# The router's product of a small MoE decoder step, written to two column tiles of TensorE

## The chip, the cores and the metric

The kernel runs on one core of one Trainium2 chip. The metric is the device time of one execution in microseconds, the median of three runs. TensorE multiplies: a matmul holds a stationary operand (here 128 rows by up to 128 columns, put there by a weight load) and streams a moving operand past it, and the result lands in a bank of PSUM, one partition for each stationary column. ScalarE (ACT), VectorE (DVE) and GpSimd (POOL) do the rest, and SyncE (SP) issues most of the DMAs. Each engine runs its own list of instructions in order, and they wait for each other through semaphores.

## The reference

One step of a one-layer decoder for 512 prompt tokens and 8 sample tokens, model width 1024: a mixing layer, cross-attention to a memory, and a mixture of experts with 64 experts, of which each token takes 8. All is float32. What the change touches is the start of the last part:

```python
def route(h, w_r, bias):
    scores = jax.nn.sigmoid(h.astype(jnp.float32) @ w_r.astype(jnp.float32))   # (T, 1024) @ (1024, 64)
    biased = scores + bias.astype(jnp.float32)
    ...

def moe_ffn(x, g, w_r, bias, w_gate, w_up, w_down, s_gate, s_up, s_down):
    h = rms_norm(x, g).reshape(B * S, D)
    eidx, gw = route(h, w_r, bias)
    y = routed_experts(h, eidx, gw, w_gate, w_up, w_down)
    y = y + (jax.nn.silu(h @ s_gate) * (h @ s_up)) @ s_down
```

## The kernel before, in words

Activations lie transposed: the model width on the 128 partitions in KD = 8 tiles of k, the 520 tokens (NT) along the free axis. A matmul of 520 tokens doesn't fit in one PSUM bank of 512 float32, so products go in two halves of HALF = 260 tokens, one for each bank of a pair. There are three pairs (six banks) for products, and `pS`, a further two, for the sums of squares and the slots of the experts.

The order in which TensorE makes its products is written out by hand in `product_order` (L195). `Products` (L84) gives each product a pair, or one bank where the entry has a third field 1, in turn, and lets TensorE wait until the product that had the place before was taken by the engine named in its entry. `made` counts the products made; other engines and SP's queue wait for such counts.

The stretch in question:

- The output projection of the attention, products `x2` 0 to 7 (L188, called from `into_residual`, L1781), with weights split into two parts. VectorE adds each to the residual `xT` (L1307). ScalarE squares it (L822) and writes `h3`, the residual times the norm's gain (L1023), by tiles of k.
- After the eighth product TensorE makes the first half of the router's product, k = 0 to 3 (`router`, L1882 to L1891, product `rt`). The stationary operand is `rw[:, k, :]`, 128x64, and the moving operand a half of `h3[:, k, :]`. Both halves of the tokens write to partitions 0 to 63, one to each bank of a pair.
- Then the sums of squares: 2 matmuls at L1660 (each instruction leaves two records or more in float32) and those of L1663, each of one moving column. ScalarE takes the root (L819).
- Then the router's second half, k = 4 to 7.
- Then the residual goes back to rows: `xR` 0 to 4 (L1896), eight transposes for a tile of tokens. After tile 0 five transposes (L1908) turn the logits `logT`, which ScalarE copied out of PSUM (L1027), into rows (product `rtT`). ScalarE copies `xR` 0 (L1030), loads the sigmoid's table and makes the scores from `rtT` (L1036). The copies of the other tiles follow. POOL stores the rows of x (L739).
- `nb3` spreads the inverse roots over the partitions, `hR` 0 to 4 bring the normed rows to ScalarE (L1042), from where SP stores them (L610). VectorE chooses the experts (L1450 to L1491).
- The shared expert's gate and up products `sg`, `su` (L1648), with the count of the tokens for each expert between (`pos`, L1927 and L1929). VectorE scales the gate (L1496, which waits for SP's stores of the rows) and multiplies (L1501), and cuts the gate weights into bfloat16 parts (L1509).
- Then the loop over blocks of 96 slots (four to a turn): gather the rows (L755), transpose (L1966), gate and up (L1979, L1988, L1995), down (L2013), and add the rows to the result in HBM (L771). The shared down product (L1939) is spread over the first blocks. SP loads the first experts' weights as soon as `x2` 7 is made (L599, L602 to L606), and each later one when the product that used its room is made (L621 to L630).

Of the kernel before, what the change touches and what calls it, by code (L numbers as in the profile page):

```python
# [16 lines left out]
ACT, ALU, AX = mybir.ActivationFunctionType, mybir.AluOpType, mybir.AxisListType  # L17

P = 128
# [2 lines left out]
SEQ, DEC = 512, 8  # L22
NT = SEQ + DEC
HALF = NT // 2
TT = SEQ // P
TILES = [(t * P, P) for t in range(TT)] + [(SEQ, DEC)]
NTT = len(TILES)
# [7 lines left out]
NE, NG, EG, TOPG = 64, 8, 8, 4  # L35
# [159 lines left out]
def product_order():  # L195
    o = [(("xT", t), "dve") for t in range(NTT)] + [("par", "dve"), ("nb1", "dve"), ("sta", "dve")]
    o += [(("z", m), "act") for m in (4, 5, 6, 7, 8, 9, 10, 11)]
    for i in range(KP):
        o += [(("r", i), "act"), (("i", i), "act")]
    o += [(("mT", q), "act") for q in range(2)]  # L200
    o += [(("z", m), "act") for m in range(4)] + [("st", "act")]
    o += [(("K", t), "act") for t in range(MT)] + [(("yp", g), "act") for g in range(KP)] + [(("V", 0), "act"), (("KT", 0), "act")]
    o += [("nbp", "dve"), (("KT", 1), "act"), (("V", 1), "act"), ("nbr", "dve"), ("hl", "act")]
    o += [(("x1", m), "dve") for m in range(KD)]
    for m in range(KD):
        if m >= 2 and m % 2 == 0:
            o.append((("qs", m // 2 - 1), "act", 1))
        o.append((("q", m), "act"))
    o.append((("qs", HEADS - 1), "act", 1))
    for n in range(len(STEPS) + BEHIND):  # L210
        if n < len(STEPS):
            o.append((("s", *STEPS[n]), "act", 1))
        if n == 14:
            o.append(("smx", "dve", 1))
        if n == 15:
            o.append(("smb", "dve", 1))
        if n == 17:
            o.append(("ssm", "dve", 1))
        if n >= BEHIND:
            h, t = STEPS[n - BEHIND]  # L220
            o.append((("pT", h, t), "act", 1))
            if h and t % 2:
                o.append((("o", h - 1, t // 2), "act", 1))
    o += [(("o", HEADS - 1, 0), "act", 1), (("o", HEADS - 1, 1), "act", 1)]
    o += [("oS", "act"), ("oST", "act", 1)]
    o += [(("x2", m), "dve") for m in range(KD)]
    o += [("rt", "act"), (("xR", 0), "act"), ("rtT", "act")]
    o += [(("xR", t), "act") for t in range(1, NTT)] + [("nb3", "act")]
    o += [(("hR", t), "act") for t in range(NTT)]
    o += [(("sg", 0), "dve", 2, 1), (("su", 0), "dve", 2, 2), ("pos", "dve", 2, 0), (("sg", 1), "dve", 2, 1)]  # L230
    o += [("tab", "dve", 2, 0), (("su", 1), "dve", 2, 2), (("sd", 0), "act", 2, 0), (("sd", 1), "act", 2, 2)]
    o += [(("sd", 2), "act", 2, 2), (("sd", 3), "act", 2, 2), (("sd", 4), "act", 2, 2)]
    return o


def trunk(nc, x_prompt, x_sample, state_pool, state_conv, state_h, cache_mem_k, cache_mem_v, mem_prompt, norm_mix,
# [5 lines left out]
    with ExitStack() as ctx:  # L242
# [45 lines left out]
        regL = sb("regL", [P, 14640])  # L288
        par = sb("par", [P, NROWS])
        ident = sb("ident", [P, P])  # L290
# [3 lines left out]
        def view(reg, at, *shape):  # L294
            n = 1
            for s in shape:
                n *= s
            v = reg[:, at:at + n]
            if len(shape) == 2:
                v = v.rearrange("p (a b) -> p a b", a=shape[0])  # L300
            elif len(shape) == 3:
                v = v.rearrange("p (a b c) -> p a b c", a=shape[0], b=shape[1])
            return v


        ssq, rs = small[:, 0:5], small[:, 5:10]
# [65 lines left out]
        rw = view(regC, 6144, KD, NE)  # L372
        sco = view(regC, 6656, NTT, NE)
# [5 lines left out]
        h3, rsb = view(regL, 0, KD, NT), xT[:, 0, :]  # L379
# [39 lines left out]
        swl = view(regL, 8816, RING)  # L419
        gath = [view(regL, 8824 + D * j, D) for j in range(PAIR)]  # L420
        hX = view(regL, 12024, KD - CUT_K, SLOTS)
        logT = view(regL, 13944, 2, HALF)
        sil = view(regL, 12920, FE)
        act = view(regL, 13176, FE)
        yX = [view(regL, 0 + D * j, D) for j in range(RING)]
# [9 lines left out]
        pair = [ctx.enter_context(nc.psum_tensor(f"pair{j}", [P, 2, 512], F32)) for j in range(3)]  # L435
        bank = [pair[j // 2][:, j % 2, :] for j in range(6)]
# [4 lines left out]
        J = Products(product_order(), made, {"act": act_took, "dve": dve_took})  # L441
# [369 lines left out]
        def _(a):  # L811
# [34 lines left out]
            for i in range(KP):  # L846
                Z.cut_hi(a, 2 * i + 3)
                Z.cut_hi(a, 2 * i + 4)
                p = J.wait_made(a, ("z", 4 + i))
                J.take(a.copy(halves(uR[:, i, CBUF:CBUF + NT]), pair[p][:, :, 0:HALF]), ("z", 4 + i))  # L850
            for i in range(KP):
                Z.cut_hi(a, 2 * (KP + i) + 3)
                Z.cut_hi(a, 2 * (KP + i) + 4)
                p = J.wait_made(a, ("z", 8 + i))
# [11 lines left out]
            for i in range(KP):  # L866
                for what, out, bias in (("r", rT, "gate_a_b"), ("i", iT, "gate_x_b")):
                    p = J.wait_made(a, (what, i))
# [4 lines left out]
            for q in range(2):  # L873
                p = J.wait_made(a, ("mT", q))
                for j in range(4):
                    k = 4 * q + j
                    cl = COL["norm_mem"] + k
                    ins = a.activation(mT[:, k, :], pair[p][:, j // 2, (j % 2) * NMEM:(j % 2 + 1) * NMEM], ACT.Copy,
                                       scale=par[:, cl:cl + 1])
                J.take(ins, ("mT", q))  # L880
            for g in range(KP):
                Z.cut_hi(a, 2 * (2 * KP + g) + 3)
                Z.cut_hi(a, 2 * (2 * KP + g) + 4)
                p = J.wait_made(a, ("z", g))
                J.take(a.copy(halves(uP[:, g, PBUF:PBUF + NT]), pair[p][:, :, 0:HALF]), ("z", g))

            p = J.wait_made(a, "st")
# [24 lines left out]
            for g in range(KP):  # L912
                p = J.wait_made(a, ("yp", g))
# [21 lines left out]
            p = J.wait_made(a, "hl")  # L935
# [22 lines left out]
            for m in range(KD):  # L958
# [6 lines left out]
                p = J.wait_made(a, ("q", m))  # L965
# [9 lines left out]
            for n in range(len(STEPS) + BEHIND):  # L975
                if n < len(STEPS):
                    q = J.wait_made(a, ("s", *STEPS[n]))
                    r = n % 4
                    a.wait_ge(att_max, n + 1)
                    if n >= 4:  # L980
                        a.wait_ge(made, J.no[("pT", *STEPS[n - 4])] + 1)
                    J.take(a.activation(pr[:, r, :], bank[q][:, 0:NMEM], ACT.Exp, bias=nmax[:, r:r + 1],
                                        scale=rs_scale[:, STEPS[n][1]:STEPS[n][1] + 1], accum_out=asum[:, r:r + 1]), ("s", *STEPS[n]))
# [7 lines left out]
                if n >= BEHIND:  # L991
                    h, t = STEPS[n - BEHIND]
                    q = J.wait_made(a, ("pT", h, t))
# [16 lines left out]
            p = J.wait_made(a, "oS")  # L1010
            J.take(a.copy(oSr[0:DEC, :].rearrange("p (h n) -> p h n", h=2), pair[p][0:DEC, :, :]), "oS")
            q = J.wait_made(a, "oST")
# [10 lines left out]
                a.activation(h3[:, m, :], xT[:, m, :], ACT.Copy, scale=par[:, cl:cl + 1]).then_inc(h3_made, 1)  # L1023
            rooted(D)

            p = J.wait_made(a, "rt")
            J.take(a.copy(logT[0:NE], pair[p][0:NE, :, 0:HALF]), "rt")  # L1027
            for t, (t0, n) in enumerate(TILES):
                p = J.wait_made(a, ("xR", t))
                J.take(a.copy(xrow[t][0:n, :].rearrange("p (h n) -> p h n", h=2), pair[p][0:n, :, :]), ("xR", t))  # L1030
                if t == 0:
                    a.wait_ge(inverse, c.n[id(root)])
                    p = J.wait_made(a, "rtT")
                    a.wait_ge(sco_ones, 1)
                    for u, (u0, w) in enumerate(TILES):
                        ins = a.activation(sco[0:w, u, :], pair[p][0:w, 0, u * NE:(u + 1) * NE], ACT.Sigmoid, scale=rs[0:w, u:u + 1])  # L1036
                    J.take(ins, "rtT")
            p = J.wait_made(a, "nb3")
            J.take(a.copy(halves(rsb), pair[p][:, :, 0:HALF]), "nb3")
            for t, (t0, n) in enumerate(TILES):  # L1040
                p = J.wait_made(a, ("hR", t))
                J.take(a.activation(hrow[t][0:n, :].rearrange("p (h n) -> p h n", h=2), pair[p][0:n, :, :], ACT.Copy,  # L1042
                                    scale=rs[0:n, t:t + 1]), ("hR", t))
# [86 lines left out]
            for j, t in enumerate(LAST_ORDER):  # L1130
                n = TILES[t][1]
# [506 lines left out]
        def _(pe):  # L1638
# [51 lines left out]
            for t, (t0, n) in enumerate(TILES):  # L1690
                p = J.begin(pe, ("xT", t))
                pe.wait_ge(x_in[t], 16)
                for k in range(KD):
                    ins = pe.transpose(pair[p][:, k // 4, (k % 4) * n:(k % 4 + 1) * n], xraw[0:n, t, k * P:(k + 1) * P], ident[0:n, 0:n])
                J.made_by(ins)
            pe.wait_ge(rows_in, 16 * 12)
            p = J.begin(pe, "par")
# [3 lines left out]
            p = J.begin(pe, "sta")  # L1701
            for k in range(KP):
                ks = slice(k * P, (k + 1) * P)
                n = DEC * PBUF
                pe.transpose(pair[p][:, 0, k * n:(k + 1) * n], rawP[0:n, ks], ident[0:n, 0:n])
                n = DEC * CBUF
                pe.transpose(pair[p][:, 1, k * n:(k + 1) * n], rawC[0:n, ks], ident[0:n, 0:n])
                ins = pe.transpose(pair[p][:, 1, 96 + k * DEC:96 + (k + 1) * DEC], rawH[0:DEC, ks], ident[0:DEC, 0:DEC])
# [10 lines left out]
            for q in range(2):  # L1719
                p = J.begin(pe, ("mT", q))  # L1720
                for j in range(4):
                    for t in range(MT):
                        k = 4 * q + j
                        ins = pe.transpose(pair[p][:, j // 2, (j % 2) * NMEM + t * P:(j % 2) * NMEM + (t + 1) * P],
                                           mraw[:, t, k * P:(k + 1) * P], ident[:, :])
# [4 lines left out]
            p = J.begin(pe, "st")  # L1730
# [149 lines left out]
            J.made_by(ins)  # L1880
            pe.wait_ge(o_lo_made, KD + 1)
            def router(ks):  # L1882
                p = J.begin(pe, "rt") if ks[0] == 0 else J.place[J.no["rt"]]
                pe.wait_ge(rw_in, 32)
                for k in ks:
                    pe.wait_ge(h3_made, k + 1)
                    for h in range(2):
                        ins = pe.matmul(pair[p][0:NE, h, 0:HALF], rw[:, k, :], h3[:, k, h * HALF:(h + 1) * HALF],
                                        start=k == 0, stop=k == KD - 1, skip_group_check=True)
                if ks[-1] == KD - 1:  # L1890
                    J.made_by(ins)  # L1891
# [9 lines left out]
            for t, (t0, n) in enumerate(TILES):  # L1901
                rows_of(("xR", t), xT, t0, n)
                if t == 0:
                    p = J.begin(pe, "rtT")
                    J.wait_taken(pe, "rt")
                    logits = logT.rearrange("p h n -> p (h n)")
                    for u, (u0, w) in enumerate(TILES):
                        ins = pe.transpose(pair[p][0:w, 0, u * NE:(u + 1) * NE], logits[0:NE, u0:u0 + w], ident[0:NE, 0:NE])  # L1908
                    J.made_by(ins)
            spread("nb3")  # L1910
            for t, (t0, n) in enumerate(TILES):
# [174 lines left out]
```

## Time and profile before

| | us |
|---|---|
| median of 3 runs | 1120.57 |
| lowest, highest | 1118.73, 1123.2 |
| span of the profiled execution | 1119.9 |

The profile holds one execution on the core. Its page counts busy time of each engine (PE is TensorE's matmuls, PEld its weight loads), and gives the chain that ended last: from the last instruction back to what released each step. A float32 matmul leaves two records. The windows give busy time, granted clock of TensorE as a share of 2.4 GHz, and the share in which the DMA engines were busy, for a stretch. Times in the rows are from the start of the span.

### The profile page before, as it was taken

How to read it: one execution, taken by the hardware profiler on the slowest of the kernel's cores; microseconds unless marked ns; L12 is line 12 of the kernel's file. 1: busy time of each engine (PE TensorE's matmuls, PEld its weight loads, DVE VectorE, ACT ScalarE, POOL GpSimd, SP SyncE). 2: the span in 40 equal slices, each digit the busy share in tenths (PEclk: the TensorE clock that was granted, in tenths of full speed). 3: DMA queues.
4: the chain of work that ended last, by engine and by line, in shares of the span. 5: the costliest groups of instructions: out<-in, count | busy, mean ns of one | idle time of the engine just before them, and what ended most of it. 6: DMA issues, size and time to landing. Idle time of an engine off the chain costs nothing.

```text
span 1119.9 us, 18353 instructions
## 1 busy us (share of the span) xinstructions
PE 1072.6 (96%) x5829; PEld 788.4 (70%) x5829; DVE 812.1 (73%) x1605; ACT 632.2 (56%) x932; POOL 239.8 (21%) x204
## 2 busy tenths in 40 slices
PE   6999999999999999999999999999999999999991
PEld 5998458998559786566666666666666667666661
DVE  4734824647733254689998999999999998889893
ACT  4384344434724432566676666766666676667663
POOL 1001220210000111322233322323223332332231
PEclk8999999999999999999999999999999999999996
DMA  9501325061932543999999999999999999999955
GB/s 304 217 1 59 144 110 227 30 277 66 401 115 123 235 181 117 263 304 362 364 368 371 367 362 370 360 366 357 371 365 370 365 365 364 365 359 355 359 142 176
DMA packets 63557, 301.70 MB, mean 269 GB/s; under 512 B 13175, under 2 KB 15843, under 8 KB 36886
## 3 DMA queue, kind: packets, MB, share of 16 engines
q1 hardware_dynamic: 47038, 261.93, 60.8%
q0 software_dynamic: 16480, 39.24, 14.7%
q8 instruction: 25, 0.41, 0.1%
q14 instruction: 14, 0.11, 0.0%
HBM read 282.65 MB, written 36.17 MB: 285 GB/s over the span
## 4 chain that ended last, share of the span: by engine, by line
PE 89%; DMA 5%; DVE 2%; ACT 2%; issue 1%; SPq 1%; DVEq 0%; POOLq 0%; ACTq 0%
PE pair L188 18%; PE pair L1988 15%; PE pair L2013 15%; PE pair L1979 10%; PE pair L1995 8%; PE pair L1744 5%; PE pair L1966 5%; PE pair L1648 3%; DMA regB<-in_exp_w_down 2%; PE pair L1871 2%; PE pair L1939 1%; PE pair L1826 1%; PE pair L2002 1%; PE pS L1951 1%; DMA regA<-in_w_in 1%
## 5 line engine op out<-in xcount | busy, mean ns | idle before, releaser
L771 POOL DMA_INDIRECT acc_rows<-regL x64 | 120.4, 1881 | 423.3 <-DMA acc_rows<-regL 218.1
L2013 PE MATMUL pair<-hi_parts,act_parts 128*96 128x512 f32 x512 | 163.2, 400 | 1.2 <-DVE act_parts L1586 1.2
L1988 PE MATMUL pair<-hi_parts,x_parts 128*96 128x512 f32 x512 | 132.4, 401 | 0.0
L2013 PEld LDWEIGHTS pair<-hi_parts,act_parts 128*96 128x96 f32 x512 | 79.6, 165 | 28.2 <-DVE act_parts L1586 1.3
L1988 PEld LDWEIGHTS pair<-hi_parts,x_parts 128*96 128x96 f32 x512 | 79.7, 165 | 27.8 <-issue 1.9
L188 PE MATMUL pair<-h_hi,w_parts 128*128 128x260 f32 x384 | 83.2, 285 | 0.4 <-DVE y_lo L1170 0.4
L755 POOL DMA_INDIRECT regL<-h_rows,regL x67 | 70.2, 1048 | 58.8 <-DVE regL L1432 29.7
L1582 DVE TENSOR_TENSOR regB_lo<-regB,hi_parts 128x2048 fp32r<-128x2048 f32 x32 | 73.1, 2284 | 10.0 <-ACT hi_parts L1084 10.0
L1582 DVE TENSOR_TENSOR regA_lo<-regA,hi_parts 128x2048 fp32r<-128x2048 f32 x32 | 73.1, 2284 | 8.3 <-ACT hi_parts L1084 8.3
L1592 DVE TENSOR_SCALAR regL<-pair,regL 96x512 f32<-96x512 f32 x64 | 47.7, 745 | 41.0 <-PE pair L2013 40.6
L1066 ACT ACTIVATE regL<-pair 96x256 f32<-96x256 f32 x64 | 24.2, 379 | 93.3 <-PE pair L1995 93.2
L188 PE MATMUL pair<-h_hi,win_parts 128*128 128x260 f32 x384 | 71.6, 288 | 4.4 <-DVE h_lo L1170 4.4
L1439 DVE TENSOR_TENSOR regA_lo<-regA,hi_parts 128x2048 fp32r<-128x2048 f32 x32 | 73.4, 2292 | 2.6 <-ACT hi_parts L1090 2.6
L1966 PEld LDWEIGHTS pair<-ident,regL 96*128 96x128 f32 x520 | 67.9, 202 | 9.7 <-DMA regL<-h_rows,regL 2.6
L1084 ACT CAST hi_parts<-regA 128x2048 fp32r<-128x2048 f32 x32 | 61.1, 1911 | 23.0 <-DMA regA<-in_exp_w_down 23.0
L1084 ACT CAST hi_parts<-regB 128x2048 fp32r<-128x2048 f32 x32 | 61.2, 1912 | 22.3 <-DMA regB<-in_exp_w_down 22.3
L1988 PE MATMUL pair<-hi_more,x_parts 128*96 128x512 f32 x256 | 70.3, 396 | 0.0
L1966 PE MATMUL pair<-ident,regL 96*128 96x96 f32 x520 | 66.8, 271 | 2.5 <-DMA regL<-h_rows,regL 2.5
L188 PEld LDWEIGHTS pair<-h_hi,w_parts 128*128 128x128 f32 x384 | 64.2, 190 | 0.6 <-DVE y_lo L1170 0.6
L188 PEld LDWEIGHTS pair<-h_hi,win_parts 128*128 128x128 f32 x384 | 60.2, 192 | 5.5 <-issue 3.9
L1979 PE MATMUL pair<-regA,regL 128*96 128x512 f32 x128 | 61.9, 606 | 0.8 <-DVE regL L1577 0.8
L1090 ACT CAST hi_parts<-regA 128x2048 fp32r<-128x2048 f32 x32 | 61.7, 1929 | 0.7 <-issue 0.7
(364 smaller groups left out, 2438.4 us busy)
## 6 DMA issues: line engine op xcount, KB each, us to landing
regA<-in_exp_w_gate SPq DMA_DIRECT2D x32, 1024.0 KB, 9.2
regA<-in_exp_w_up SPq DMA_DIRECT2D x32, 1024.0 KB, 16.9
regA<-in_exp_w_down SPq DMA_DIRECT2D x32, 1024.0 KB
regB<-in_exp_w_down SPq DMA_DIRECT2D x32, 1024.0 KB, 19.6
regB<-in_exp_w_gate SPq DMA_DIRECT2D x16, 1024.0 KB
regB<-in_exp_w_up SPq DMA_DIRECT2D x16, 1024.0 KB
regC<-in_exp_w_gate SPq DMA_DIRECT2D x16, 1024.0 KB, 9.1
regC<-in_exp_w_up SPq DMA_DIRECT2D x16, 1024.0 KB, 19.4
```

What stands on the lines that cost most here:

```text
L188: ins = pe.matmul(pair[p][:, h, 0:HALF], w, x[:, k, cols], start=k == 0 and i == 0, stop=k == KD - 1 and i == 2)
L755: pool.indirect_dma_start(gath[g][0:SLOTS, :], None, h_rows, bass.IndirectOffsetOnAxis(ap=idx[0:SLOTS, r:r + 1].bitcast(U32), axis=0), bou ...
L771: pool.indirect_dma_start(acc_rows, bass.IndirectOffsetOnAxis(ap=sidx[0:SLOTS, r:r + 1].bitcast(U32), axis=0), yX[r][0:SLOTS, :], None, bo ...
L1084: a.copy(wd_his[r % PAIR], WD[r]).then_inc(wd_hi, 1)
L1090: a.copy(gu_his[r % PAIR].rearrange("p s k f -> p s (k f)"), WG[r][:, :, 0:HALF_K * FE]).then_inc(gu_hi, 1)
L1439: v.tensor_tensor(GU_LO[r][:, :, 0:HALF_K * FE], WG[r][:, :, 0:HALF_K * FE], gu_his[r % PAIR].bitcast(F32).rearrange("p s k f -> p s (k f) ...
L1582: v.tensor_tensor(WD_LO[r], WD[r], wd_his[r % PAIR].bitcast(F32), ALU.subtract).then_inc(wd_lo, 1)
L1966: ins = pe.transpose(pair[1][:, k // 4, (k % 4) * SLOTS:(k % 4 + 1) * SLOTS], g3[0:SLOTS, k, :], ident[0:SLOTS, 0:SLOTS])
L1979: pe.matmul(gu_out, hX[:, k - CUT_K, :], w[:, :, k, :], start=k == CUT_K, stop=False, skip_group_check=True)
L1988: pe.matmul(gu_out, x_parts[:, x, k, :], hi, start=False, stop=False, skip_group_check=True)
L1995: ins = pe.matmul(gu_out, x_parts[:, 0, k, :], w[:, :, k, :], start=False, stop=k == CUT_K - 1, skip_group_check=True)
L2013: ins = pe.matmul(pair[2][0:SLOTS, h, :], act_parts[:, x, k, :], w[:, k, h * 512:(h + 1) * 512], start=k == 0 and s == 0, stop=k == KF - 1 ...
```

## The change

The router's two matmuls of one k write to the same bank, the first to partitions 0 to 63 and the second to partitions 64 to 127, which are the array's column tiles 0 and 64. The first streams tokens 0 to 263, the second 256 to 519, so that both are 264 wide and the second starts at a multiple of a token tile; tokens 256 to 263 are made twice and taken from the second. `rt` takes one bank in place of a pair. ScalarE copies one 128x264 tile in place of 64x520. The five transposes read partitions 0 to 63 for token tiles 0 and 1 and partitions 64 to 127 for tiles 2 to 4, with the matching part of the identity, and write to bank 0 or 1 of their pair; the sigmoids read from there.

```diff
+SIDE = 2 * P
+SIDE_N = NT - SIDE
...
-    o += [("rt", "act"), (("xR", 0), "act"), ("rtT", "act")]
+    o += [("rt", "act", 1), (("xR", 0), "act"), ("rtT", "act")]
...
-        logT = view(regL, 13944, 2, HALF)
+        logT = view(regL, 13944, SIDE_N)
...
-            p = J.wait_made(a, "rt")
-            J.take(a.copy(logT[0:NE], pair[p][0:NE, :, 0:HALF]), "rt")
+            q = J.wait_made(a, "rt")
+            J.take(a.copy(logT, bank[q][:, 0:SIDE_N]), "rt")
...
-                        ins = a.activation(sco[0:w, u, :], pair[p][0:w, 0, u * NE:(u + 1) * NE], ACT.Sigmoid, scale=rs[0:w, u:u + 1])
+                        ins = a.activation(sco[0:w, u, :], pair[p][0:w, int(u0 >= SIDE), u * NE:(u + 1) * NE], ACT.Sigmoid, scale=rs[0:w, u:u + 1])
...
-                p = J.begin(pe, "rt") if ks[0] == 0 else J.place[J.no["rt"]]
+                q = J.begin(pe, "rt") if ks[0] == 0 else J.place[J.no["rt"]]
...
-                        ins = pe.matmul(pair[p][0:NE, h, 0:HALF], rw[:, k, :], h3[:, k, h * HALF:(h + 1) * HALF],
+                        ins = pe.matmul(bank[q][h * NE:(h + 1) * NE, 0:SIDE_N], rw[:, k, :], h3[:, k, h * SIDE:h * SIDE + SIDE_N],
...
-                    logits = logT.rearrange("p h n -> p (h n)")
                     for u, (u0, w) in enumerate(TILES):
-                        ins = pe.transpose(pair[p][0:w, 0, u * NE:(u + 1) * NE], logits[0:NE, u0:u0 + w], ident[0:NE, 0:NE])
+                        h = int(u0 >= SIDE)
+                        side = slice(h * NE, (h + 1) * NE)
+                        ins = pe.transpose(pair[p][0:w, h, u * NE:(u + 1) * NE], logT[side, u0 - h * SIDE:u0 - h * SIDE + w], ident[side, side])
```

## Rows read from the trace of the kernel before

**Rows 1.** The page: TensorE's busy time, and the chain's shares by engine.

```profile
PE 1072.6 (96%) x5829; PEld 788.4 (70%) x5829; DVE 812.1 (73%) x1605; ACT 632.2 (56%) x932; POOL 239.8 (21%) x204
...
PE 89%; DMA 5%; DVE 2%; ACT 2%; issue 1%; SPq 1%; DVEq 0%; POOLq 0%; ACTq 0%
```

**Rows 2.** The chain of waits, 360 to 420 us: start, length, engine, line.

```profile
374.63 3.65 PE pair L1888 x16
378.28 0.32 PE pS L1660 x2
378.59 2.12 PE pS L1663 x20
380.72 5.34 PE pair L1888 x16
386.06 1.04 PE pair L1896 x8
...
387.12 0.45 ACT regL L1030
...
388.15 1.28 ACT L1036
...
399.12 14.27 PE pair L1648 x64
413.38 3.29 PE pair L1927 x30
...
417.79 2.25 PE pair L1648 x10
```

**Rows 3.** Windows: PE, PEld, DVE, ACT, POOL busy; then clock, DMA share, GB/s.

```profile
374.56:378.28 3.72, 3.72 (x18) 2.18 (x17) 0.70 (x1) 2.54 (x3) 0.00 (x0) 1.00 0.61 227
...
380.72:381.85 1.13, 1.13 (x6) 0.72 (x7) 0.19 (x1) 0.27 (x1) 0.86 (x6) 0.99 1.03 428
381.85:385.27 3.42, 3.42 (x10) 1.80 (x9) 0.00 (x0) 0.00 (x0) 1.12 (x8) 0.50 1.00 417
```

**Rows 4.** Timeline of the weight loads in the second half of the router's product.

```profile
382.18 0.23 PEld L1888 LDWEIGHTS pair<-regL,regC 128*64 128x64 f32 x1 [0.20 <-issue]
382.61 0.23 PEld L1888 LDWEIGHTS pair<-regL,regC 128*64 128x64 f32 x1 [0.20 <-issue]
```

**Rows 5.** Instructions of L1888: durations in ns, least, median, most.

```profile
L1888 PEld LDWEIGHTS pair<-regL,regC x32: 133/137/231, 374.6 to 385.5; 128*64 128x64 f32 x32
L1888 PE MATMUL pair<-regL,regC x32: 382/383/641, 374.6 to 385.7; 128*64 128x260 f32 x32
```

**Rows 6.** Weight loads of L1663, the sums of squares, 375 to 382 us.

```profile
L1663 PEld LDWEIGHTS pS<-ones,regL x20: 85/192/192, 378.4 to 380.5; 128*128 128x128 f32 x16, 128*8 128x8 f32 x4
```

**Rows 7.** Timeline of ScalarE around the router.

```profile
375.39 0.64 ACT L822 ACTIVATE regL<-xT 128x520 f32<-128x520 f32 x1 [4.48 <-DVE xT L1307]
375.94 0.71 ACT L1023 ACTIVATE regL<-xT,par 128x520 f32<-128x520 f32 x1
...
386.09 0.59 ACT L1027 COPY regL<-pair 64x520 f32<-64x520 f32 x1 [5.07 <-PE pair L1888]
```

**Rows 8.** Timeline: SP's first expert load, and VectorE ahead of the slots.

```profile
374.66 0.33 SPq L602 DMA_DIRECT2D regA<-in_exp_w_gate  x1
...
406.63 0.70 DVE L1496 TENSOR_TENSOR regL<-xT,pair 128x520 f32<-128x520 f32 x1 [2.87 <-DMA h_rows<-regL]
...
409.10 0.33 DVE L1509 CAST regL<-regL 128x320 bf16<-128x320 f32 x1
```

**Rows 9.** A window of the expert loop.

```profile
560.00:640.00 80.00, 80.00 (x395) 54.81 (x394) 72.57 (x121) 54.10 (x73) 23.80 (x16) 1.00 1.02 368
```

**Rows 10.** The chain of waits at the first blocks.

```profile
439.88 5.16 PE pair L1939 x8
...
452.33 3.46 PE pair L1939 x8
```

**Rows 11.** A window at the first of these two.

```profile
440.00:443.00 3.00, 3.00 (x4) 1.01 (x3) 0.82 (x2) 0.84 (x3) 0.00 (x0) 0.50 0.99 259
```

## The prediction, made before the changed kernel was run

> **What bounds the kernel now.** I read the page first: busy times and the chain that ended last [rows 1]. TensorE is busy for 96% of the span and holds 89% of the chain, so time taken out of TensorE's own sequence comes off the end unless something else is late there. Then I cut the chain to the stretch around the router [rows 2]. The reader is to see that from 374.63 to 387.10 us every step of the chain is TensorE: the first half of the router's product (16 records, 3.65 us), the sums of squares (0.32 and 2.12 us), the second half (16 records, 5.34 us), then the first tile's transposes. The router is thus on the path with 3.65 + 5.34 = 8.99 us, 0.8% of the span; nothing else that the change touches is longer than 1.1 us. The two halves do equal work, four k of two matmuls, each of which leaves two records, and yet differ by 1.69 us. The windows say why [rows 3]: the granted clock is 1.00 (2.4 GHz) in the first half, and 0.50 (1.2 GHz) from 381.85 to 385.27 in the second, after the sums of squares, whose moving operands are one column wide. At full clock a record takes 3.65/16 = 0.228 us; at half clock the weight loads start 0.43 us apart [rows 4].
>
> The run that was profiled has a span of 1119.9 us, 0.67 us under the median of 1120.57; the three times lie between 1118.73 and 1123.20. I take differences against the span and put them on the median. I count within 0.5% (5.6 us) as no change, about what a measurement of this kernel can tell.
>
> **The product.** Nothing is removed in number: 16 matmuls and 32 records stay, 264 columns in place of 260 (+1.5%, 0.13 us in 8.99 if they were serial). What moves is where the second of two matmuls writes: partitions 64 to 127, so that it uses the other 64 columns of the array and may stream while the first does. No row of before has two column tiles, so both ends come from near rows. At one end the tiles run one after the other and nothing is saved. At the other end they overlap fully. The order of records is a a b b for each k (two of the first tile, two of the second); records of one tile must follow each other, so the second a runs with the first b, and the second b with the next first a. 16 records then take 9 steps in place of 16. What can lengthen a step is the weight load. Loads of 64 columns have 133 to 137 ns each [rows 5], and today lie wholly under a record. The sums of squares show the rate at which loads follow each other when matmuls are next to nothing: 2.12 us for 20 of them, 106 ns for mostly 128 columns [rows 2, 6], so about 53 ns for 64 (an estimate, taken in proportion). If a load is hidden a step is 0.228 us; if it starts only with its forerunner's record it adds 0.06. Nine steps take 2.05 to 2.6 us. I take 2.2, near the hidden case, because loads in these rows start well inside the records before them.
>
> First half: 3.65 - 2.2 = **1.45 us** saved. Second half, at full clock: 5.34 - 2.2 = 3.1 us; wholly at half clock nine steps of 0.43 take 3.9, which saves 1.4. In this execution the second half began 1.13 us before the clock fell. It would now begin 1.45 us earlier and be over in 2.2, so it should end at about the time of the fall. The half clock then meets the transposes of the first tile, 1.04 us [rows 2], which could at most double: up to 1 us given back; I take 0.4. Second half: **2.6 us** saved. Between 1.4 and 3.3 are the ends.
>
> A rule of the Trainium skill speaks against the full overlap, and another for it. In these rows 16 loads take 2.18 us of busy time inside 3.72 us in which TensorE never stops [rows 3], all in one row group. Its page "TensorE: Matmul & The Clock Gate", section "The mechanism" in Part 3, says that a weight load overlaps matmuls in flight only where the row groups differ; the trace disagrees for a single tile. The same page of the Trainium skill, section "Measured speedup vs the span model" has three column tiles at 2.38 times the speed of serial ones, 79% of the ideal; by that ratio two tiles would give about 1.6 times, and the sum below would be about 4 us all the same (an estimate).
>
> **What stands around it.** The copy of the logits (L1027) goes from 64x520 to 128x264. It took 0.59 us from 386.09, and ended at 386.68, before the first tile's transposes did at 387.10 [rows 2, 7]; shorter or not, it is hidden by them, and would cost at most 0.5 us without them. The five transposes of the logits stay five, three of them now from partitions 64 to 127 into the other bank. They lie beside the copy of the first tile (L1030), which is followed by a table load of 1.28 us before the sigmoids read them [rows 2]: nothing. Their loads and row group change at most by a few tenths, under that 1.28. "rt" asks for one bank in place of two; the next product starts at an even bank, so every later place is the same, and nobody waits for another bank than before.
>
> Starting the sums of squares earlier needs their inputs: the last square (L822) ends at 376.03 and the last h3 tile at 376.65 [rows 7]. The sums would start at 376.8, so they don't wait; 0.8 us is left, and that is the next stall if the first half shrank by more than 2.2. The expert loads that SP issues from 374.66 hang on the last x2 product, ahead of the router, and don't move [rows 8]. POOL's stores of x rows and SP's stores of h rows are issued some 4 us earlier into busy DMA engines, so their landing hardly moves. VectorE waited for the h rows until 406.63 [rows 8]; it then gates only the second shared gate at 417.79, which has 10 us of room. Its three casts end at about 409.4, and the product that it takes next, made at 413.38, would be made at 409.3: no loss on the chain. From there TensorE leads again. In the expert loop it is busy for 80.00 of 80 us while the DMA share is 1.02 [rows 9]; both are full, but each reload waits for a product of TensorE, so both start earlier and the shift reaches the end.
>
> **The sum:** 1.45 + 2.6 = 4.05 us, 0.36%. 1119.9 - 4.05 = 1115.85 for the profiled span, **1116.5 us** for the median.
>
> **The rivals.**
> (a) The forecast: the tiles overlap, the clock takes back a little. Range 1115 to 1118.
> (b) No overlap: the change does not do what it says. Against it: today's loads and records are already pipelined. For it: no row shows two tiles at once, and each instruction leaves two records of one tile, so the streams might stay in order. Time 1120.6, or 1120.7 with the four added columns.
> (c) Overlap, but the half clock covers the second half (saves 1.4) and the loads show (first half saves 1.05): 2.4 us, 1118.1. For it: the fall came after the sums of squares, and the second half moves closer to them, so it may come as that half starts.
> (d) Slower. One mechanism: with alternating tiles each weight load waits for the other tile's record to end. All 32 records then pay 0.135 us [rows 5], 4.3 us, and time stands at 1124.9. It passes my bound of 5.6 us only if the clock is also low for most of the second half: 11 records more at 0.43 in place of 0.228 add 2.2 us, 1127.1. Against it are the loads inside records in [rows 3]. The Trainium skill's rule on row groups, cited above, would be this mechanism, as both tiles share one.
> (e) More than forecast: full overlap (1.6), the second half wholly at full clock (3.3), and another fall of the clock gone. That fall begins at 440, after TensorE's wait for the first gather, and makes eight matmuls take 5.16 us that later take 3.46 [rows 10, 11]: 1.7 us. Together 6.6 us, 1114.0. For it: both falls came after thin or no work of TensorE, and the second may land elsewhere once the work stands 4 us earlier. Against it: that wait itself stays.
>
> **Chances.** (a) 0.52, (b) 0.16, (c) 0.16, (d) 0.05, (e) 0.11. The range takes in (a), (c), (b) and the upper part of (e): 1114.0 to 1121.2; (d) and the rest of (e), and the scatter of a median of three beyond it, are left out. Faster by over 0.5%: (e) and the edge of (a), 0.14. Slower by over 0.5%: 0.03, since (d) needs the clock too. Within: 0.83.
>
> **What would show it.** In the changed profile the router's first half should last 2.0 to 2.6 us with 16 records still, starting in pairs; the second half 2.0 to 3.9, and the row of the clock says which. Two halves of 3.65 and over show (b); records further than 0.3 us apart at full clock show (d). The transposes of the first tile should begin at about 382 in place of 386.06, and the first shared gate at about 395.1 in place of 399.12 [rows 2]. The forecast is wrong if that shift is there and the end isn't earlier, which would put the fault in what I said of the DMA engines.

## The result, and the profile after

The changed kernel takes 1114.69 us (median of 6, 1110.94 to 1117.11) against 1119.51 for the kernel before, measured beside it. The two medians are 4.82 us apart (0.43%); the ratio of the two sets of runs is 0.9945, 95% interval 0.9928 to 0.9962, a gain of 0.4 to 0.7%. Two later comparisons gave 0.9961 (0.9945 to 0.9977) and 0.9953 (0.9936 to 0.9971). The kernel before against itself gave 1.0007 (0.9994 to 1.0020), so the gain is real and near 0.5%, some 4 to 6 us.

The first profile after has a span of 1110.2 us. Its chain of waits answers to [rows 2] (start, length, engine, line):

```profile
372.33 1.93 PE pair L1890 x16
374.26 0.32 PE pS L1662 x2
374.58 2.12 PE pS L1665 x20
376.70 1.93 PE pair L1890 x16
378.63 1.04 PE pair L1898 x8
...
379.69 0.33 ACT regL L1032
...
380.73 1.28 ACT L1038
...
391.71 14.27 PE pair L1650 x64
```

The product still has twice 16 records, but each half lasts 1.93 us in place of 3.65 and 5.34. All else in the stretch is as long as before. From the product's start to the first shared gate it is 19.38 us, where [rows 2] have 24.49. The 5.11 us between are the two halves, 1.72 + 3.41, less hundredths.

The instructions of the product, for [rows 5] (durations in ns, least, median, most):

```profile
L1890 PEld LDWEIGHTS pair<-regL,regC x32: 132/137/137, 372.3 to 378.0; 128*64 128x64 f32 x32
L1890 PE MATMUL pair<-regL,regC x32: 386/386/437, 372.3 to 378.2; 128*64 128x264 f32 x32
```

A record is no shorter than before (386 against 383 ns); more of them are under way at a time. Since the ends of matmuls are modelled in a profile, the starts are the better witness: in the kernel before a record starts every 0.22 us, in the changed kernel two records start within 0.01 us of each other every 0.22 us. The windows of the two halves, for [rows 3] (PE, PEld, DVE, ACT, POOL busy; clock, DMA share, GB/s):

```profile
372.33:374.26 1.93, 1.93 (x18) 1.06 (x17) 0.70 (x1) 1.16 (x2) 0.00 (x0) 1.00 0.41 68
...
376.70:378.63 1.93, 1.93 (x18) 1.06 (x18) 0.19 (x1) 0.27 (x1) 1.66 (x11) 1.00 0.98 416
```

The clock is full in both, while it was half for 3.42 us of the second half in [rows 3]. The copy of the logits and its cover, for [rows 7]:

```profile
378.68 0.38 ACT L1029 COPY regL<-pair 128x264 f32<-128x264 f32 x1 [1.67 <-PE pair L1890]
379.69 1.01 ACT L1032 COPY regL<-pair 128x1024 f32<-128x1024 f32 x1 [0.63 <-PE pair L1898]
```

The copy ends at 379.06, before the transposes of the first tile do at 379.67, so it is still hidden.

The two spans differ by 9.7 us, more than the times do. The product starts 2.30 us earlier, before the change can act, and the rest behind the first shared gate is 2.3 us shorter. In that rest, a fall of the clock in the first shared down product [rows 10, 11] is missing this time:

```profile
432.42 3.46 PE pair L1942 x8
```

One pair of profiles is thus a poor witness for half a per cent. What follows takes stretches out of 17 of them.

### The profile page after: what moved, and what is told of

Same layout as the page of the kernel before. It is cut to its first block, busy times and chain, and to the rows that moved or that the text cites. A ratio compares the mean times of both kernels' runs of the same rounds, so it can differ in the third digit from the quotient of the medians.

```text
span 1110.2 us, 18354 instructions
## 1 busy us (share of the span) xinstructions
PE 1062.9 (96%) x5829; PEld 783.1 (71%) x5829; DVE 812.5 (73%) x1605; ACT 632.9 (57%) x932; POOL 237.3 (21%) x204
## 4 chain that ended last, share of the span: by engine, by line
PE 89%; DMA 5%; DVE 2%; ACT 2%; issue 1%; SPq 1%; DVEq 0%; POOLq 0%; ACTq 0%
PE pair L190 18%; PE pair L1991 15%; PE pair L2016 15%; PE pair L1982 10%; PE pair L1998 8%; PE pair L1746 5%; PE pair L1969 5%; PE pair L1650 3%; DMA regB<-in_exp_w_down 2%; PE pair L1873 2%; PE pair L1942 1%; PE pair L1828 1%; PE pair L2005 1%; PE pS L1954 1%; DMA regA<-in_w_in 1%
## 5 line engine op out<-in xcount | busy, mean ns | idle before, releaser
L757 POOL DMA_INDIRECT regL<-h_rows,regL x67 | 66.9, 999 | 54.9 <-DVE regL L1434 24.5
```

Of the source, the lines that this page charges most:

```text
L757: pool.indirect_dma_start(gath[g][0:SLOTS, :], None, h_rows, bass.IndirectOffsetOnAxis(ap=idx[0:SLOTS, r:r + 1].bitcast(U32), axis=0), bou ...
```

## The experiments

Three theories stood against each other. **Theory 1**: records of different tiles stream side by side. **Theory 2**: the placement or the narrower copy gives the gain. **Theory 3**: most of the gain is the clock. The ratios below are to the kernel before, measured beside each run.

**The same tiles, one after the other.** Within each half, all matmuls of tile 0 come first, then all of tile 64.

```diff
-                for k in ks:
+                for h, k in [(h, k) for h in range(2) for k in ks]:
                     pe.wait_ge(h3_made, k + 1)
-                    for h in range(2):
```

> The changed kernel with the same two column tiles, but within each half of the product all matmuls of tile 0 first and then all of tile 64. Theory 1 (streams of neighbouring records in different tiles overlap): only one place in each half has such neighbours, so a half takes 15 steps of 0.22 us, 3.3 to 3.5 us at full clock in place of 1.93, and the time is that of before less 0.3 to 0.5 us, or 1118 to 1120. Theory 2 (the placement in one bank or the narrower copy gives the gain, not the overlap): both halves stay at 1.93 us and the time is that of the changed kernel. Theory 3 (most of the gain is the clock): the halves at full clock stay as short as after, and only a row of low clock makes one longer.

Ratio 0.9976 (0.9960 to 0.9993). The chain:

```profile
374.78 2.87 PE pair L1890 x16
377.65 0.32 PE pS L1662 x2
377.97 2.12 PE pS L1665 x20
380.09 2.87 PE pair L1890 x16
```

Placement, width and copy are those of the changed kernel, and 0.94 us of each half are lost at full clock. That decides against theory 2 as the whole cause and, for these two stretches, against theory 3. The time, 1118.33 us, is the one that theory 1 gave, but the length of the halves is not: 2.87 us is between 1.93 and the 3.3 to 3.5 that I expected if only the neighbours at the border overlapped. The windows of the first half show where tile 64 comes in (number of records under way in the first brackets):

```profile
375.36:375.58 0.22, 0.22 (x3) 0.14 (x1) 1.00 0.00 0
375.58:375.80 0.22, 0.22 (x4) 0.15 (x3) 1.00 1.06 112
375.80:376.02 0.22, 0.22 (x5) 0.19 (x3) 1.00 3.92 484
376.02:376.24 0.22, 0.22 (x6) 0.19 (x3) 1.00 0.00 0
```

The first record of tile 64 starts 0.95 us after the first of tile 0. Tile 0 had then started five of its eight records, 0.22 us apart, and three were still to start; from there on the two tiles run side by side.

**Turning the order for odd k.** Tile 0, 64, 64, 0, so that two matmuls of one tile follow each other.

```diff
-                    for h in range(2):
+                    for h in ((0, 1) if k % 2 == 0 else (1, 0)):
```

> The changed kernel with the order of tiles turned for every odd k: tile 0, 64, 64, 0, 0, 64, 64, 0. A matmul leaves two records a. If only neighbouring records of different tiles stream together (a a b b a a b b gives 9 steps), then here two matmuls of one tile follow each other and each half has 16 records in 12 steps: 2.65 us at full clock, 0.7 us more than after. If later records can pass over a waiting one of the other tile (each tile a stream of its own), both halves stay at 1.9 us. If nothing overlaps: 3.65 us.

Both halves took 1.93 us, as in the changed kernel. Overlap between next neighbours alone would be 12 steps. The measured 1.93 is the second case of the expectation: later records pass over one that waits for its own tile.

```profile
372.29 1.93 PE pair L1890 x16
...
376.66 1.93 PE pair L1890 x16
```

**Four records of a tile in a row.** Two k of tile 0, two of tile 64, and again.

```diff
-                for k in ks:
+                for h, k in [(h, k) for pair_k in (0, 2) for h in range(2) for k in ks[pair_k:pair_k + 2]]:
                     pe.wait_ge(h3_made, k + 1)
-                    for h in range(2):
```

> The changed kernel with the tiles alternating by two k: in each half four records of tile 0, four of tile 64, four, four. With all eight records of a tile in a row a half took 2.87 us, 13 steps of 0.22, so tile 64 began while three records of tile 0 were still to end. Theory A: each tile takes one running and about two waiting records, and only then does the next in line stand still; then four in a row are hidden nearly as well as two, and each half lasts 9 to 10 steps, 2.0 to 2.2 us. Theory B: only what stands next to each other overlaps: three borders, 13 steps, 2.9 us.

```profile
372.56 1.98 PE pair L1890 x16
...
376.98 3.57 PE pair L1890 x16
```

The first half, 1.98 us, is what theory A said, and far from B's 2.9. The first record of tile 64 starts 0.01 us after the first of tile 0, with three records of tile 0 ahead of it that had not started. Runs of two and four records cost 0.05 us apart, a run of eight costs 0.94. The second half lies in a fall of the clock:

```profile
374.00:376.00 2.00, 2.00 (x20) 1.56 (x16) 0.00 (x0) 1.87 (x2) 0.00 (x0) 1.00 0.76 319
376.00:378.00 2.00, 2.00 (x16) 1.56 (x17) 0.19 (x1) 0.27 (x1) 0.82 (x5) 0.70 1.00 422
378.00:380.00 2.00, 2.00 (x12) 1.19 (x10) 0.00 (x0) 0.00 (x0) 1.17 (x9) 0.50 1.02 418
```

So the fall had not gone with the change. It can come to a kernel with overlapping tiles too.

**Alternating in the first half, in a row in the second.**

```diff
-                for k in ks:
+                for h, k in [(h, k) for h in range(2) for k in ks] if ks[0] else [(h, k) for k in ks for h in range(2)]:
                     pe.wait_ge(h3_made, k + 1)
-                    for h in range(2):
```

> The changed kernel with the tiles alternating in the first half (k 0 to 3) and one after the other in the second (k 4 to 7). Theory 1: first half 1.93 us; second half 3.4 us at full clock, up to 5 us if the clock falls in it as it did before. The time is 1.5 to 3.4 us above the changed kernel, near 1117. Theory 3 (the fall of the clock in the second half is due to where the work stands, and went because it moved 1.7 us earlier): the second half is all at full clock here too, 3.4 us.

Ratio 0.9980 (0.9966 to 0.9993), near 1118.5 and not 1117. The halves are 1.93 and 4.46 us, the second with a fall in it:

```profile
373.62 1.93 PE pair L1890 x16
375.56 0.32 PE pS L1662 x2
375.87 2.13 PE pS L1665 x20
378.00 4.46 PE pair L1890 x16
```

```profile
378.00:380.00 2.00, 2.00 (x6) 1.16 (x8) 0.19 (x1) 0.27 (x1) 1.73 (x11) 0.50 1.01 422
```

Each half takes the overlap by itself. The full clock that theory 3 expected here was not seen. The first half was worth as much as in the changed kernel, yet the second again met the fall.

**The whole product ahead of the sums of squares, one tile.** The kernel before, with k 0 to 7 in one piece.

```diff
-            into_residual("x2", lambda m: X.product(pe, pair, m, o_hi, o_lo), meanwhile=lambda: router(range(HALF_K)))
-            router(range(HALF_K, KD))
+            into_residual("x2", lambda m: X.product(pe, pair, m, o_hi, o_lo), meanwhile=lambda: router(range(KD)))
```

> The kernel before with the whole router product (k 0 to 7) ahead of the sums of squares, one tile as before. It takes away the thin stretch between the halves. If the fall of the clock in the second half was caused by the sums of squares ahead of it, the product is 7.3 us in one piece at full clock, and the kernel is up to 1.7 us faster than before, unless the fall then meets the transposes behind. If the fall lies anywhere by chance, it's about as before, within 1 us.

Ratio 0.9988 (0.9971 to 1.0006), not told from 1. The product took 7.16 us for 32 records. The clock fell all the same, behind the sums of squares, now over the transposes:

```profile
373.43 7.16 PE pair L1888 x32
380.58 0.32 PE pS L1660 x2
380.90 2.12 PE pS L1663 x20
383.02 1.33 PE pair L1896 x8
...
385.08 4.75 PE pair L1896 x32
```

```profile
384.00:386.00 2.00, 2.00 (x12) 1.50 (x11) 0.00 (x0) 1.59 (x2) 1.51 (x10) 0.50 1.02 430
```

**More looks at both kernels.** The changed kernel and the kernel before ran again as they are, for the count of falls and for the times.

> The changed kernel unaltered, for a second profile and more times. Theory 1 (overlap): both halves of the product last 1.93 us again at full clock. The ratio to before should be 0.994 to 0.997: 3.4 us (7.30 - 3.86) are saved in every execution, and 1.7 us more in those where the clock of the kernel before falls in the second half. Theory 3 (most of the gain beyond 3.4 us is falls of the clock at other places, that come by chance): falls appear in this profile at some of 324, 378 and 436 us, and its span is up to 5 us longer than the 1110.2 of the first.

> The kernel before unaltered against itself: ratio 1.000 within 0.2%. It shows what this comparison can tell apart, and in a second profile whether the second half of the product lasts 5.3 us each time (the clock always falls there) or 3.65 in some.

> The kernel before unaltered, a third profile. In both profiles so far the second half took 5.34 us with the clock at half for 3.4 us of it. If that is bound to where the work stands, it's 5.3 us again; if it's chance, it may be 3.65.

> The changed kernel unaltered, a third profile. Halves of 1.93 us at full clock; if the fall behind the sums of squares is chance, the second half may last up to 3.6 us this time, as in the kernel with the tiles alternating by two k.

> The changed kernel unaltered, a fourth profile, with the same question as the third: 1.93 us for the second half if the fall is bound to the serial product, 3.6 in some of the profiles if it comes by chance in both kernels.

> The changed kernel unaltered, five rounds. Theory 1 alone (the overlap saves 3.44 us in every execution, the falls of the clock are as frequent in both kernels): ratio 0.9969. Theory 1 with a gain of the clock (falls are rarer after the change): 0.994 to 0.996. The profile adds one more look at whether the clock falls in the second half (1.93 or about 3.6 us).

> The kernel before unaltered, a fourth profile: the second half at 5.3 us (fall) or 3.65 (none). So far 5.34, 5.34, 3.65.

The ratios are those told with the result. The profiles, the first two included, gave:

| profile | first half | second half | product's start to first gate | first shared down product |
|---|---|---|---|---|
| before | 3.65 | 5.34 | 24.49 | 5.16 |
| before, second | 3.65 | 5.34 | 24.49 | 5.16 |
| before, third | 3.65 | 3.65 | 22.81 | 4.71 |
| before, fourth | 3.65 | 5.34 | 24.49 | 5.10 |
| after | 1.93 | 1.93 | 19.38 | 3.46 |
| after, second | 1.93 | 1.93 | 19.36 | 5.89 |
| after, third | 1.93 | 3.62 | 21.05 | 5.16 |
| after, fourth | 1.93 | 3.54 | 20.99 | 5.16 |
| after, fifth | 1.93 | 1.93 | 19.37 | 5.92 |

The third profile of before, in its chain, and the third of after, in its chain and in the window of its second half, show what the first profile of each kernel did not:

```profile
373.49 3.65 PE pair L1888 x16
377.14 0.32 PE pS L1660 x2
377.45 2.12 PE pS L1663 x20
379.58 3.65 PE pair L1888 x16
```

```profile
375.06 1.93 PE pair L1890 x16
...
379.44 3.62 PE pair L1890 x16
```

```profile
379.44:383.05 3.61, 3.61 (x17) 1.72 (x18) 0.19 (x1) 0.27 (x1) 1.98 (x13) 0.53 1.02 422
```

The fall in the second half came in 3 of 4 profiles of before and in 2 of 5 of after. Each time it costs 1.6 to 1.7 us. Without it the product takes 7.30 before and 3.86 after: the overlap by itself saves **3.44 us**. Averaged over these profiles the stretch to the first gate is 24.07 us before and 20.03 after, 4.04 apart, of which 0.6 are the unequal count of falls. The rest of the span behind it averages 720.8 and 721.6 us, and the whole spans of these profiles average 1118.8 and 1115.6, 3.2 apart.

**The first half's matmuls made twice.** The second time from the start flag on, into the same place.

```diff
-                for k in ks:
+                for k in (list(ks) + list(ks) if ks[0] == 0 else ks):
```

> The changed kernel with the first half's eight matmuls made twice into the same place (the second time from the start flag on, so the result is the same). If time of TensorE at this place passes whole to the end, the first half lasts 1.93 + 1.77 = 3.7 us and the kernel is 1.8 us slower than the changed one, near 1116.5, still 3 us faster than before. If the gain beyond the product is of another origin, the same 1.8 us separate it from the changed kernel. If the end is held by something else (the DMA engines), nothing of it is seen.

```profile
374.02 3.71 PE pair L1890 x32
...
380.17 3.29 PE pair L1890 x16
383.46 1.31 PE pair L1898 x8
```

The first half took 3.71 us for 32 records, 1.78 more, as expected. Ratio to before 0.9981 (0.9965 to 0.9997), 1118.23 us; the changed kernel stood at 0.9961 against the same runs of before. The difference of the two ratios is 2.2 us, that of the two medians 1.95, and the scatter of the single times leaves about 1.5 us to either side. Time of TensorE in this place does reach the end; that it does so whole agrees with this and is not shown more closely. The second half had a fall here too (3.29 us), and its last 0.5 us lay over the first tile's transposes: 1.31 us in place of 1.04.

**The whole product ahead, two tiles.** The edit of the fifth experiment on the changed kernel, in search of a version that the fall can't reach.

> The changed kernel with the whole router product (k 0 to 7, tiles alternating) ahead of the sums of squares. In 5 of 10 profiles so far the clock fell right behind the sums of squares while the product's second half or the transposes ran. If the second half is what such a fall costs most in (3.57 against 1.98 us), moving it ahead gains up to 1.6 us in executions with a fall, so some 0.8 us on average, and nothing in others. The product should be 16 steps and a bit, 3.7 us, at full clock each time. The root of the sums comes 1.9 us later, which the sigmoids have room for. Against: x2's last square must be there 1.9 us later only, so no new wait. I expect a ratio of 0.994 to 0.997.

> The changed kernel with the whole product ahead of the sums of squares, once more beside the changed kernel on one chip. In its first profile the fall met the transposes and gave nothing to the product (3.71 us for 32 records). If the fall is what it saves, it is 0.5 to 1 us faster than the changed kernel; if not, the two agree within 0.1%.

The product took 3.71 us in both, for 32 records. The clock fell in both behind the sums of squares, at some 380.6 us in the first, over the transposes:

```profile
373.50 3.71 PE pair L1890 x32
377.21 0.32 PE pS L1662 x2
377.53 2.12 PE pS L1665 x20
379.65 1.02 PE pair L1898 x8
...
381.19 5.02 PE pair L1898 x32
```

To the first gate it is 19.23 and 19.25 us with a fall in each, as against 21.0 in the changed kernel with a fall and 19.4 without. The traces show why the fall costs so little there. In the third profile of before, with no fall, TensorE waits between the transposes for ScalarE's table load and sigmoids; it is busy for 0.59 of the last 1.76 us of this wait:

```profile
385.32 1.28 ACT L1036
...
387.76 1.97 PE pair L1896 x16
```

```profile
386.00:387.76 1.76, 0.59 (x6) 0.36 (x5) 0.02 (x1) 1.75 (x7) 0.20 (x1) 1.00 1.00 419
```

A fall over these transposes uses up time in which TensorE would wait. What shows of it in the kernel with one tile is the first tile's transposes, 1.33 us in place of 1.04; the product in one piece is 0.14 shorter, and the stretch 0.15 longer. With two tiles the fall began about where the first tile's transposes ended (1.02 us), and nothing of it shows. No profile has this order without a fall, so this is worked out and not compared directly. In this stretch the expected gain is there. In the whole time it can't be seen. The ratios to before are 0.9949 (0.9935 to 0.9962) and 0.9968 (0.9954 to 0.9982), within or next to the changed kernel's three. The second expectation, 0.5 to 1 us faster beside the changed kernel's 0.9953, was not met.

## Why the prediction was right or wrong

**The bound: right.** TensorE's own sequence held the chain, and what came off the product came off the end. The stretch behind the first gate is as long as before within its scatter (718.5 to 723.5 us after, 719.7 to 721.9 before), and 1.78 us put back into the first half came back as 2.2, give or take 1.5. That the DMA engines and the h rows hold nothing up, as argued there, agrees with both.

**The first half, 1.45 us: mis-sized.** It measured 1.72, and the half took 1.93 us where 2.0 to 2.6 was said. Two parts of the step were wrong. I let a record start only beside its next neighbour, which made 9 steps; the turned order shows that each tile has its own stream, and 16 records take 8 steps of 0.22 us and 0.15 more. And I added something for the weight loads. They never showed: 1.06 us of loads lie within the 1.93 in which TensorE doesn't stop, although both tiles use the same rows. That is against what the Trainium skill's page "TensorE: Matmul & The Clock Gate" says in "The mechanism", that loads overlap matmuls in flight only where the row groups differ. The same page of the Trainium skill gives in "Measured speedup vs the span model" a ratio of 2.38 for three column tiles, by which two would be 1.6 times as fast (an estimate); the trace shows more, 3.65/1.93 = 1.89.

**The second half, 2.6 us: the step that failed.** I took the half clock in [rows 3] for a part of the kernel before, priced at 1.69 us in every execution, and placed it by its time in that trace, so that the shorter second half would be over when it came. Neither holds. The fall comes by turns, in both kernels (3 of 4 profiles of before, 2 of 5 of after), and where it came in the changed kernel it set in within 0.2 us of the start of the second half and covered nearly all of it (3.62 and 3.54 us). In the first pair of profiles the second half saved 3.41 us, 0.8 more than forecast; the overlap alone is worth 1.72 of it. That 2.6 is near 1.72 and half a fall is luck. Its own numbers, 5.34 - 2.2 - 0.4, give 2.7, not 2.6. The 0.4 us given back for transposes in the half clock is due only where a fall reaches the first tile's: it did so in no profile of the changed kernel, and with the first half made twice it cost 0.27 us there (1.31 against 1.04).

**The sum and the chances.** 4.05 us was forecast. The stretch gave 5.11 in the first pair of profiles, and 4.04 on average over nine, as 3.44 of overlap and 0.6 of unequal falls; that the average meets the forecast is luck, since a first half 0.27 too small stands beside a second half that was right only on average. The whole time gave 0.39 to 0.55% in three comparisons, or 4.4 to 6.2 us; 1116.5 us was forecast and 1114.69 measured, within the range. I put 0.83 on a change within 0.5% and only 0.14 on a larger gain. The first comparison lies at 0.55%, clearly off 1 and above the forecast of 0.36%. The range of a single execution was underrated too: times of the changed kernel run from 1110.94 to 1120.62 us.

**The rivals.** No overlap (b) and slower (d) are refuted by the first half alone, in every profile. The half clock over the second half (c) did occur, in two of five profiles, with 3.6 us, close to its 3.9; its other half, loads that show, did not. The case of full overlap with two falls gone (e) is what the first profile after shows: 5.1 us in the stretch and a down product of 3.46 us. It was luck of that execution: in each of the next four a fall met the down product, and in two the second half.

**What stays open.** The three ratios average 0.9953, or 5.3 us, while the profiles account for 3.44 in each execution and 4.0 on average in this stretch, and their whole spans differ by 3.2. The interval of each ratio is about 2 us to either side, so the last 1.3 us may be chance. Or the clock falls less often after the change, in this stretch or in others; four and five profiles can't tell that.

## What to carry to other kernels

A product with at most 64 stationary columns leaves half of the array's columns idle and costs as much as one with 128 (here 3.65 us for 16 records of 64 columns, and 14.27 for 64 records of 128 columns in the shared gate, [rows 2], 0.22 to 0.23 us each). Writing two such matmuls to partitions 0 to 63 and 64 to 127 of one bank nearly halves it (3.65 to 1.93 us), if the order alternates between the tiles at least every four records; eight in a row gave up half of the gain (0.94 of 1.72 us). Before the clock is made a term of a sum, look at more than one profile: a fall of 1.7 us that stands in one trace may be a coin toss. Such a fall cost least here where TensorE would otherwise have waited for ScalarE, over the later tiles' transposes.

## What the runs showed of the hardware

Two column tiles are two streams, and an instruction for one passes over waiting ones of the other, but not without bound: with eight records of a tile in a row the other tile began after 0.95 us, when three of the eight had not started (2.87 us in all), with four in a row at once (1.98 us). That a record can pass three that have not started, and not four, fits all four orders; it was not tried in another way.

The clock fell around the end of the sums of squares, 2.1 us of matmuls with one moving column, in 11 of 17 profiles: it went to half between 0.2 us before their end and 1.2 us behind it. In each of the 11 it stayed at half for about 3.4 us, whatever work lay under it, as in [rows 3] (3.42). A fall made 16 overlapping records last 3.3 to 3.6 us in place of 1.93, and 16 serial ones 5.34 in place of 3.65. With the product ahead and the fall over transposes, the stretch was 0.15 us longer at most than in the usual order without a fall, since TensorE had waits there that the fall used up. Why the clock falls in some executions and not in others is not shown.
